# Other PSUM banks for the last bias sum and the latent part, one low part ahead of the bias wait, small parameters behind two more weight units

## What was changed

The last bias sum goes into banks 6 and 7, and in the first layer the projection of the latent part (`mla 1 r`) starts over at bank 0. `feed("sb q")`, the call that has VectorE make the low part of the unit two places further on (`sb v`), stands ahead of the wait for the bias table instead of behind the first two score maxima. The requests for the small parameters (`up_params`, `lambda_sync`, `small_sync`) are issued ahead of unit `sb v` instead of ahead of `sb q`, and the four lambda vectors count on a semaphore of their own.

```diff
@@ lambda_sync
-                    *sig.landing("small_in", "lambda"))
+                    *sig.landing("lambda_in", "all"))
@@ tables_vector
-            dve.wait_ge(*sig.at("small_in", "lambda"))
+            dve.wait_ge(*sig.at("lambda_in", "all"))
@@ tables_tensor
             for g in range(4):
+                if g == 3:
+                    banks.turn = 6
                 b = banks.take(pe, f"bias {g}", "act_took", n=2)
@@ tensor_block1
             u = use(pe, n_("mla 1"))
+            if l == 0:
+                banks.turn = 0
             b = banks.take(pe, n_("mla 1 r"), "act_took")
@@ vector_block1
-            if l > 0:
-                feed(n_("sb q"))
+            feed(n_("sb q"))
             take_steps(tables, 1)
             if l == 0:
                 dve.wait_ge(*sig.at("tab_dve", "bias"))
...
                 k_rope()
                 c = "diff_dve"
-                feed(n_("sb q"))
             diff_max(1, 0)
@@ before_unit
-            if name == ("diff q1" if l else "sb q"):
+            if name == ("diff q1" if l else "sb v"):
                 up_params(sp, l)
                 if l == 0:
                     lambda_sync(sp)
                     small_sync(sp)
```

## The computation

```python
for i in range(DEPTH):                                   # DEPTH = 2, SEQ = 256, D_MODEL = 1024
    u = h @ w_in[i]
    u_mla, u_diff, u_sb = jnp.split(u, [MLA_IN, MLA_IN + DIFF_IN], axis=-1)
    y_mla  = mla_mixer(u_mla, ...)                       # latent c_q, c_kv and k_r (the rotary part)
    y_diff = diff_mixer(u_diff, ..., rel_bias, lq1, lk1, lq2, lk2, ...)
    y_sb   = sb_mixer(u_sb)
    h = layer_norm(DEEPNORM_ALPHA * h + concat(y_mla, y_diff, y_sb) @ w_o[i], ...)
    ...                                                  # experts, gate, second norm
# in diff_mixer, for a block of 128 queries:
bias = rel_bias[t5_bucket(rel)]
s = (q @ k.T) * scale + bias
a = softmax(s1) - lam * softmax(s2)                      # lam from lq1, lk1, lq2, lk2
```

## Where the time went without the edit

| | us |
|---|---|
| median of 3 runs | 1676.58 |
| lowest to highest | 1671.92 to 1678.33 |
| profiled execution, time / span | 1669.5 / 1668.2 |
| PE busy | 1627.7 (98%) |
| DVE busy | 889.4 (53%) |
| ACT busy | 712.9 (43%) |

### Profiler output for the unedited kernel

One profiled execution on the slowest core, in us unless ns is written; L12 is line 12 of the kernel. 1 busy time (PEld: TensorE's weight loads), 2 busy tenths in 40 slices (PEclk: granted clock), 3 DMA queues, 4 the chain that ended last, 5 costly groups with the idle time before them and its releaser, 6 DMA issues.

```text
span 1668.2 us, 25174 instructions
## 1 busy us (share of the span) xinstructions
PE 1627.7 (98%) x10724; PEld 1280.8 (77%) x10724; DVE 889.4 (53%) x1184; ACT 712.9 (43%) x1072; POOL 37.4 (2%) x56
## 2 busy tenths in 40 slices
PE   9899999998999999998999999999999999999998
PEld 9778634435978644435989998989989899988997
DVE  7787321114687311105658557655566675675555
ACT  4775211113675211113655544544456563444443
POOL 2000000000000000000010000000000100000000
PEclk9899999999999999998999999999999999999999
DMA  9738999997738999997645565556556455555552
GB/s 272 273 127 298 363 417 418 414 417 246 272 110 298 354 417 418 416 418 271 209 145 160 177 202 177 202 180 198 178 167 191 143 162 180 201 192 185 186 193 76
DMA packets 193365, 413.86 MB, mean 248 GB/s; under 512 B 16288, under 2 KB 130848, under 8 KB 176864
## 3 DMA queue, kind: packets, MB, share of 16 engines
q1 hardware_dynamic: 192096, 409.81, 68.2%
q10 hardware_dynamic: 1152, 2.36, 0.4%
HBM read 409.52 MB, written 2.62 MB: 247 GB/s over the span
## 4 chain that ended last, share of the span: by engine, by line
PE 88%; DVE 5%; DMA 3%; ACT 2%; issue 1%; POOL 0%; ACTq 0%; DVEq 0%
PE PS L1750 13%; PE PS L532 11%; PE PS L536 11%; PE PS L533 11%; PE PS L540 9%; PE PS L544 9%; PE PS L543 9%; PE PS L1773 5%; DMA weights_raw<-in_w_in 2%; PE PS L559 2%; PE PS L1726 2%; PE PS L1782 2%; DVE weights_low L508 1%; DVE hT_lo L765 1%; PE PS L1151 1%
## 5 line engine op out<-in xcount | busy, mean ns | idle before, releaser
L508 DVE TENSOR_TENSOR weights_low<-weights_raw,weights_hi 128x1024 fp32r<-128x1024 f32 x368 | 431.4, 1216 | 200.7 <-ACT weights_hi L503 196.1
L503 ACT ACTIVATE weights_hi<-weights_raw 128x1024 fp32r<-128x1024 f32 x362 | 359.5, 1045 | 134.6 <-PE PS L544 67.6
L532 PE MATMUL PS<-hT_hi,weights_hi 128*128 128x256 f32 x1440 | 406.8, 282 | 3.1 <-ACT arena L993 3.1
L536 PE MATMUL PS<-hT_hi,weights_low 128*128 128x256 f32 x1440 | 404.6, 281 | 0.0
L533 PE MATMUL PS<-hT_lo,weights_hi 128*128 128x256 f32 x1440 | 404.2, 281 | 0.0
L532 PEld LDWEIGHTS PS<-hT_hi,weights_hi 128*128 128x128 f32 x1440 | 271.6, 189 | 7.5 <-ACT weights_hi L503 3.5
L533 PEld LDWEIGHTS PS<-hT_lo,weights_hi 128*128 128x128 f32 x1440 | 271.6, 189 | 1.2
L536 PEld LDWEIGHTS PS<-hT_hi,weights_low 128*128 128x128 f32 x1440 | 271.4, 188 | 0.3
L540 PE MATMUL PS<-weights_hi,opa_hi 128*128 128x512 f32 x384 | 153.7, 400 | 0.2
L544 PE MATMUL PS<-weights_hi,opa_lo 128*128 128x512 f32 x384 | 151.9, 396 | 0.0
L543 PE MATMUL PS<-weights_low,opa_hi 128*128 128x512 f32 x384 | 151.2, 394 | 0.0
(11 more groups left out here) (344 smaller groups left out, 2376.6 us busy)
## 6 DMA issues: line engine op xcount, KB each, us to landing
weights_raw<-in_w_in SPq DMA_DIRECT2D x77, 1024.0 KB, 5.5
weights_raw<-in_w_ff SPq DMA_DIRECT2D x64, 1024.0 KB, 5.3
arena<-in_w_down SPq DMA_DIRECT2D x22, 1024.0 KB, 22.6
arena<-in_w_gate SPq DMA_DIRECT2D x20, 1024.0 KB, 14.7
weights_raw<-in_w_up SPq DMA_DIRECT2D x20, 1024.0 KB, 17.0
weights_raw<-in_w_gate SPq DMA_DIRECT2D x20, 1024.0 KB, 17.4
arena<-in_w_up SPq DMA_DIRECT2D x16, 1024.0 KB, 12.8
weights_raw<-in_w_down SPq DMA_DIRECT2D x16, 1024.0 KB, 15.5
```

The costliest lines, as they stand in the source:

```text
L503: act.activation(u.flat[0][:, c:e], u.x[:, c:e], ACT.Copy).then_inc(*sig.mark("w_hi", u.u, i))
L508: dve.tensor_tensor(u.flat[1][:, c:e], u.x[:, c:e], u.flat[0][:, c:e].bitcast(F32), ALU.subtract).then_inc(*sig.mark("w_lo", u.u, i))
L532: pe.matmul(o, w[0], x[0], start=start, stop=False)
L536: return pe.matmul(o, w[1], x[0], start=False, stop=stop)
```

## A guess before measuring

The prediction took the bias table, then VectorE, as the bound: 2.3 us saved less about 1.2 given back, near 1 us of 1676.6. With a median nearer the middle of earlier runs as likely, it said 1675.0 us, within 1669.0 to 1680.5.

## On the chip

About level: a run takes 0.42% more time than it did.

The changed kernel takes 1681.12 us (median of 9 runs, 1679.17 to 1682.62); the kernel before took 1676.58 us in runs beside it (1670.29 to 1681.16). The ratio is 1.0042 with a 95% interval of 1.0027 to 1.0056: slower by some 0.4%, about 7 us (the two medians alone lie 4.5 us apart; the runs of the kernel before spread over 10.9 us). The profiled span grew from 1668.2 to 1677.8 us.

What follows compares the result with a forecast made beforehand.

Steps and rivals of the forecast that it cites:

- the collision: At the bias table's read: some 4 MB of weights, asked for about 3 us sooner, would lie beside all of it.
- 2.3 us saved: At VectorE's wait for the bias table: moving sb v's low part there takes up to about 2.3 us off the chain.
- 1.2 given back: At the bias table's read: weights beside it make the table 1 to 2 us later, costing about half the saving.
- The bias table and then VectorE, not TensorE: Around the change: the chain runs from ScalarE's copy through the table's write and read into VectorE's softmax work.
- The low part of the weight unit sb v: On VectorE's chain with 2.36 us: fits almost whole into the 2.5 us idle before the table, saving up to 2.3.
- TensorE's wait of 3.1 us: Ahead of unit sb q: the other banks remove this wait for the last bias sum's copy, bringing nothing directly.
- The requests for the weights: Behind unit sb q: requests for w_o and three expert units move from 59.07 to about 56 us.
- The table lands 1 to 2 us later: At the bias table's read: with some 4 MB beside all of it, the table comes 1 to 2 us later.
- The way to slower that the prediction named: Table's read, 5.24 us, takes twice as long beside expert units; table 5 us late, less 2.3 saved: about 1679.5 us.
- The change stays within 0.5%: Whole kernel: chance 0.90 of within 0.5%, 0.06 of faster and 0.04 of slower by over 0.5%.
- Asking for the parameters later: At the small parameters: sb q's request moves some ten microseconds forward, but no wait on the chain hangs on it.

## Looking back

### Why the prediction was wrong: it named the collision and priced it at about a tenth

The prediction was 1675.0 us, within 1669.0 to 1680.5, from 2.3 us saved less about 1.2 given back; the kernel took 1681.12. The main cause of the slowdown is the read of the bias table, which took 16.2 instead of 5.2 us because the choice of other PSUM banks let 4 MB of weights be asked for 4.9 us sooner, ahead of that read. With those requests and the ones behind them held until the table had landed, and all else of the change kept, the kernel took 1668.08 us instead of 1681.12. With the bank choices alone the read took 15.9 us and the kernel 1681.78.

- *The bias table and then VectorE, not TensorE, set the end of this stretch.* Right. VectorE met the table at 74.4 instead of 63.6 us, and the sb scores behind its work came 8.5 us later.
- *The low part of the weight unit sb v fits into VectorE's wait for the table and saves up to 2.3 us.* Right. It ran from 60.5 to 62.9 us, ahead of the table. In the kernel without the bank choices VectorE came to the last step of q's rotation 2.3 us sooner than before. In the changed kernel this 2.3 us is what turns a table later by 10.8 us into a loss of 8.5.
- *Taking away TensorE's wait of 3.1 us for the copy of the last bias sum brings nothing directly.* Right: the copy of the last bias sum started at 50.48 instead of 50.98 us, and the write of the table took 5.7 instead of 5.3.
- *The requests for the weights move from 59.1 to about 56 us.* Too little: they moved to 54.1. The 48 matmuls that free the slot (unit sb q) started 3.7 us sooner, and without the wait they ran at a granted clock of 1.00 (2.4 GHz) in 5.9 us, behind it at a mean of 0.80 in 7.1.
- *The table lands 1 to 2 us later.* This is the term that failed. It landed 10.8 us later. The prediction gave the 1 to 2 us without working them out from the sizes of the transfers. For its first 2 us no packet of the read moved; from then on it and the weights moved packet for packet, rows of 1.5 KB against rows of 8 and then 4 KB, and over the whole read it got 49 of 323 GB/s, 15%. The way to slower that the prediction named, a read twice as long and 1679.5 us, was the right one; the read became three times as long.
- *The change stays within 0.5%, with a chance of 0.90.* That came true (0.4%), but by luck: not by 2.3 us saved less 1.2 given back, but by 2.3 saved less 10.8.
- *Asking for the parameters later changes nothing on the chain.* Borne out as far as tested: with the parameters in their new place and the banks as before, the read took 3.5 us a transfer and the kernel 1669.03 us.

The share follows from the rows. The table comes back in rows of 1.5 KB (384 floats), the expert units in rows of 8 KB (four times 512 floats), and with one row of each in turn the table has 1.5 of 9.5 KB, 16%. From 62 to 67 us the changed kernel moved 192 packets of the table and 194 of the weights, and the table had 16% of the bytes. Beside the w_o unit with rows of 4 KB it was 215 to 217 and 25%. With the expert units cut to rows of 2 KB it was 359 to 360 and 43%, the read fell to 10.9 us and the kernel took 1674.53 us. The Trainium skill says in "DMA: Bandwidth & Descriptors", section "Queues, rings and completion order", that each DMA engine goes round the queues that have work and switches at packet boundaries only. The traces here agree (192 to 194, 215 to 217 and 359 to 360 packets), though the counts do not show the order on one engine.

Three things were not traced to an end. Beside busy neighbours the first packet of the read came over 2 us later than without them. Of the 9.6 us between the spans 1.1 arise after the sb scores. And where the requests and the read start within about two microseconds of each other, as in the kernel before and in the one without the bank choices, runs lie 10 to 11 us apart, while the changed kernel, the one with the requests held and the one with the banks alone stay within 3 to 4 us, and the one with rows of 2 KB within 6.5. That the order of requests and read varies from run to run there would fit, but it is not shown: only short runs of these two kernels were profiled.

### What to carry to other kernels

A wait that is off the critical chain can still pace the prefetch behind it: before removing one, list which buffers come free sooner, which transfers that lets go, and which small transfer on the chain they will then overlap. Price the overlap by how the rows compare, not by bytes shared evenly: here a transfer of 1.5 KB rows had 16% of the bytes beside rows of 8 KB, 25% beside rows of 4 KB and 43% beside rows of 2 KB. Where a small transfer gates the chain, hold the large prefetch until it has landed if its data is needed much later. Here that one wait turned a change that lost 0.4% into one that gains 0.3%.

### What the runs showed of the hardware

Transfers issued by two engines contended although each has its own queue: the four 192 KB reads on ScalarE's queue went from 3.6 to 13.3 us (medians) when 4 MB stood ahead of them on SyncE's queue, and were back at 3.9 us when they did not. The Trainium skill says in "DMA: Bandwidth & Descriptors", section "Issuing engines are not separate DMA queues", that transfers run on the same 16 DMA engines and interleave whichever engine started them; the trace agrees. While both queues had work they moved nearly equal numbers of packets: 194 and 192 with rows of 8 KB against 1.5 KB, 217 and 215 with 4 KB, 360 and 359 with 2 KB. Cutting the rows of the three expert units from 8 to 2 KB shortened the longest of the four reads from 16.2 to 10.9 us at nearly the same total rate (323 and 314 GB/s). Two waits of TensorE, of 3.1 and 3.2 us, were each followed by matmuls at a granted clock of 0.50 (1.2 GHz).
